# All of kf in the x loop as one 512-column piece a chunk, with qf, uq and vf behind the loop

### What does this kernel compute?

```python
h = _rmsnorm(x, mix_norm_g) @ w_in
c_q, c_kv, k_rope, q_f, k_f, v_f, f_logit = split(h)     # 384, 256, 32, 512, 512, 512, 8 columns
q = (_rmsnorm(c_q, cq_g) @ w_uq)                         # uq; MLA attention, with uk and uv from c_kv
log_f = log_sigmoid(f_logit + f_bias); cum = cumsum(log_f, axis=1)
s = q_f @ k_f.T * HD ** -0.5 + cum_q - cum_k             # forgetting attention (FOX)
o_fox = softmax(causal(s)) @ v_f
```

### What was edited?

kf0 and kf1, 256 columns each, become one gemm kf of 512 columns, all of whose pieces run in the x loop. The ckvf take moves ahead of the last kf piece. The steps behind the loop are listed anew: qf, uq and vf pieces stand between the steps of the statistics, forget and cum, where kf1 pieces stood. Two slot regions (kf first) now end with kf's last piece.

```diff
--- before.py
+++ after.py
@@ -46,19 +46,19 @@
 LAST_GROUP = len(FF_GROUPS) - 1
 
 
-GEMMS = {"ckvf": (CKVF, KD, 1), "cq": (Q_LORA, KD, 2), "kf0": (256, KD, 2), "kf1": (256, KD, 4), "qf": (512, KD, 2),
+GEMMS = {"ckvf": (CKVF, KD, 1), "cq": (Q_LORA, KD, 2), "kf": (HALF, KD, 2), "qf": (512, KD, 2),
          "vf": (512, KD, 2), "uq": (768, 3, 1), "uk": (512, CKV, 2), "uv": (512, CKV, 2), "mk": (512, KD, 2),
          "mv": (512, KD, 2), "wof": (1024, PAIRS, 1), "mq": (512, KD, 2)}
 for _h in range(2):
     GEMMS |= {f"wom{_h}": (HALF, PAIRS, 2), f"mo{_h}": (HALF, H_MEM, 2), f"down{_h}": (HALF, D_FF // P, 2)}
 for _j, (_f0, _w) in enumerate(FF_GROUPS):
     GEMMS[f"gate{_j}"] = GEMMS[f"up{_j}"] = (SIDES * _w, KD, 1)
-TOKEN_GEMMS = ("ckvf", "kf0", "kf1", "vf", "uk", "uv", "mk", "mv")
+TOKEN_GEMMS = ("ckvf", "kf", "vf", "uk", "uv", "mk", "mv")
 MEM_SLABS = 2
 
 
 RESULTS = {"ckvf": [(("ckvf", t), ("DVE",)) for t in range(NT)], "cq": [(("cq",), ("DVE",))],
-           "kf0": [(("kf", p), ("DVE",)) for p in (0, 1)], "kf1": [(("kf", p), ("DVE",)) for p in (2, 3)],
+           "kf": [(("kf", p), ("DVE",)) for p in range(PAIRS)],
            "vf": [(("vf", t), ("DVE" if t % 2 else "ACT",)) for t in range(NT)], "qf": [(("qf",), ("ACT",))],
            "uq": [(("uq",), ("ACT",))], "uk": [(("uk", p), ("DVE",)) for p in range(PAIRS)],
            "uv": [(("uv", t), ("DVE" if t % 2 else "ACT",)) for t in range(NT)],
@@ -86,12 +86,11 @@
 
 STEPS = [("warm",)]
 for _k in range(KD):
-    STEPS += [("x", _k)] + gemm("ckvf", _k, _k + 1) + (gemm("kf0", _k - 1, _k) if _k else [])
-STEPS += gemm("kf0", KD - 1) + take("ckvf") + [("masks",)] + gemm("cq", 0, 4) + [("x stats",)] + gemm("cq", 4) + take("cq")
-STEPS += [("ckvT", 0), ("ckvT", 1), ("cqT",)] + gemm("kf1", 0, 2) + [("x row",), ("cq sum",)] + take("kf0") + gemm("kf1", 2, 3)
-STEPS += [("forget",)] + gemm("kf1", 3, 6) + [("forget log",)] + gemm("uq")
-STEPS += gemm("qf", 0, 4) + [("forget halves",)] + take("uq") + gemm("qf", 4) + take("qf") + gemm("kf1", 6, 7) + [("qfT",)]
-STEPS += [("cum",)] + gemm("kf1", 7) + [("qnT",), ("qrT",)] + gemm("vf", 0, 1) + take("kf1") + gemm("vf", 1, 2) + [("mem", 0)]
+    STEPS += [("x", _k)] + gemm("ckvf", _k, _k + 1) + (gemm("kf", _k - 1, _k) if _k else [])
+STEPS += take("ckvf") + gemm("kf", KD - 1) + [("masks",)] + gemm("cq", 0, 4) + [("x stats",)] + gemm("cq", 4) + take("cq")
+STEPS += [("ckvT", 0), ("ckvT", 1), ("cqT",)] + gemm("qf", 0, 4) + [("x row",), ("cq sum",)] + gemm("qf", 4) + take("kf") + take("qf")
+STEPS += gemm("uq") + [("forget",)] + gemm("vf", 0, 1) + take("uq") + [("forget log",), ("qfT",), ("qnT",), ("forget halves",)]
+STEPS += gemm("vf", 1, 2) + [("cum",), ("qrT",), ("mem", 0)]
 STEPS += gemm("vf", 2, 3) + [("S", FOX, 0), ("exp", FOX, 0)] + gemm("vf", 3, 4) + [("mem", 1)] + gemm("vf", 4, 5) + [("S", FOX, 1)]
 STEPS += [("PT", FOX, 0), ("PT", FOX, 1), ("exp", FOX, 1)] + gemm("vf", 5) + take("vf") + gemm("uk", 0, 1) + [("krT",), ("ckv row",)]
 STEPS += attend(FOX, 0) + [("PT", FOX, 2)] + attend(FOX, 1) + [("PT", FOX, 3)] + gemm("uk", 1) + attend(FOX, 2) + attend(FOX, 3)
@@ -224,7 +223,7 @@
 TABLE = {"sel": 2 * PAIRS, "before": NT, "first_after": NT, "after": NT, "rope_own": 2 * ROPE, "f_bias": NH, "rope": 2 * NT * ROPE}
 TABLE_AT = {g: sum(list(TABLE.values())[:i]) for i, g in enumerate(TABLE)}
 TABLES = sum(TABLE.values())
-GAIN_OF = {"ckvf": "mix", "vf": "mix", "kf0": "mix", "kf1": "mix", "uk": "ckv", "uv": "ckv", "mk": "memkv", "mv": "memkv"}
+GAIN_OF = {"ckvf": "mix", "vf": "mix", "kf": "mix", "uk": "ckv", "uv": "ckv", "mk": "memkv", "mv": "memkv"}
 
 
 X_DONE = STEPS.index(("x", KD - 1))
@@ -262,12 +261,12 @@
 SPLIT_COUNT = [sum(not direct(m) for m in range(n + 1)) for n in range(NP)]
 
 
-PARTED = ("ckvf", "kf0")
+PARTED = ("ckvf", "kf")
 
 
 REGIONS = [("raw", i, None, None) for i in range(RAW)]
 REGIONS += [("nat first", 0, None, ("gemm", "ckvf", KD - 1))]
-REGIONS += [("kf first", i, None, ("gemm", ("kf0", "kf1")[i], KD - 1)) for i in range(2)]
+REGIONS += [("kf first", i, None, ("gemm", "kf", KD - 1)) for i in range(2)]
 REGIONS += [("ckv first", i, None, ("ckvT", i)) for i in range(CKV)]
 REGIONS += [("km first", i, None, ("gemm", "uk", CKV - 1)) for i in range(2)]
 REGIONS += [("x raw", i, ("x", 2 * i + 1), ("gemm", ("vf", "uv")[i // 2], (KD, CKV)[i // 2] - 1)) for i in range(4)]
@@ -626,8 +625,8 @@
                 sp.dma_start(x_raw[:, k, :], a["xt"][k]).then_inc(x_loaded[k], 16)
                 load_piece("ckvf", k)
                 if k:
-                    load_piece("kf0", k - 1)
-            load_piece("kf0", KD - 1)
+                    load_piece("kf", k - 1)
+            load_piece("kf", KD - 1)
             sp.dma_start(tables[:, :], a["tables"]).then_inc(tables_loaded, 16)
             for slab in SLABS:
                 if slab[0] not in PARTED:
@@ -717,7 +716,7 @@
                     link(power(st(QC_SUM), st(QC_SUM)))
                     link(pool.tensor_tensor(st(QC_RSTD), st(QC_SUM), st(X_RSTD + 4), ALU.mult))
                     pool.tensor_scalar(st(QC_RSTD), st(QC_RSTD), -MLA_SCALE, None, ALU.mult).then_inc(q_factors, 1)
-                elif kind == "take" and step[1] == "kf1":
+                elif kind == "take" and step[1] == "kf":
                     pool.wait_ge(*taken(("kf", PAIRS - 1), "DVE"))
                     pool.dma_start(resid[:, :], a["x_rows"]).then_inc(resid_loaded, 16)
                 elif kind == "mem":
@@ -1040,7 +1039,7 @@
                     elif name == "cq":
                         src = full(("cq",))
                         dve.tensor_copy(cq_nat[:, :], src[:, 0:192]).then_inc(read(("cq",), "DVE"), 1)
-                    elif name in ("kf0", "kf1"):
+                    elif name == "kf":
                         dve.wait_ge(*taken(("x row",), "ACT"))
                         for key, _ in RESULTS[name]:
                             src = full(key)
@@ -1325,7 +1324,7 @@
                         mm = product(bank[use[key][0]][:, 0:WIDTH[n]], (src[:, i, 0, ts], src[:, i, 1, ts]), halves(n), first, last)
                         if last:
                             mm.then_inc(full(key), 1)
-                elif name in ("kf0", "kf1", "uk"):
+                elif name in ("kf", "uk"):
                     src = ckv_t if name == "uk" else xt
                     for c, key in enumerate(keys):
                         cs = slice(c * P, (c + 1) * P)
@@ -1615,7 +1614,7 @@
         heads = range(4 * s, 4 * s + 4)
         uq_sides.append(np.concatenate([uq[:, h, :HD] for h in heads]
                                        + [uq[:, 4 * s + i, HD:] for i in range(4)], axis=1))
-    out = {"ckvf": chunks(np.concatenate([ckv, kr, f], axis=1)), "kf0": chunks(kf[:, :256]), "kf1": chunks(kf[:, 256:]),
+    out = {"ckvf": chunks(np.concatenate([ckv, kr, f], axis=1)), "kf": chunks(kf),
            "vf": chunks(vf), "uk": chunks(flat(ukv[:, :, 0])), "uv": chunks(flat(ukv[:, :, 1])),
            "mk": chunks(flat(mkv[:, :, 0])), "mv": chunks(flat(mkv[:, :, 1])),
            "cq": sided(cq, every, halved(192)), "qf": sided(qf, every, halved(256)),
```

### What did one profiled run look like?

One profiled execution on the slowest core, in us unless ns is written; L12 is line 12 of the kernel. 1 busy time (PEld: TensorE's weight loads), 2 busy tenths in 40 slices (PEclk: granted clock), 3 DMA queues, 4 the chain that ended last, 5 costly groups with the idle time before them and its releaser, 6 DMA issues.

```text
span 221.5 us, 4380 instructions; the slowest of 8 cores (219.3 to 221.5 us)
## 1 busy us (share of the span) xinstructions
PE 209.9 (95%) x1382; PEld 144.5 (65%) x1382; DVE 88.5 (40%) x163; ACT 77.6 (35%) x157; POOL 39.0 (18%) x61
## 2 busy tenths in 40 slices
PE   6599999999999999999999999999999999999980
PEld 2499987866886788866499777775333334466860
DVE  2589945674682835546356263212101001010101
ACT  2768633644664554326335222221030110400001
POOL 7699902410041500010100201000000000000000
PEclk9889999999999999999999999999999999999996
DMA  4999999999999999362999999999999999999401
GB/s 94 281 288 306 310 331 338 336 348 324 311 334 324 325 317 304 119 209 81 347 317 312 292 335 325 353 334 305 310 300 336 319 351 340 338 311 337 169 0 47
DMA packets 20821, 62.90 MB, mean 284 GB/s; under 512 B 2496, under 2 KB 4928, under 8 KB 20800
## 3 DMA queue, kind: packets, MB, share of 16 engines
q1 hardware_dynamic: 20624, 62.11, 86.8%
q0 software_dynamic: 176, 0.52, 0.8%
HBM read 62.36 MB, written 0.26 MB: 283 GB/s over the span
## 4 chain that ended last, share of the span: by engine, by line
PE 92%; DMA 2%; ACT 1%; issue 1%; DVE 1%; SPq 0%; DVEq 0%; ACTq 0%
PE bank L1285 37%; PE bank L1277 15%; PE bank L1279 14%; PE bank L1278 14%; PE bank L1292 5%; DMA first_nat<-in_w 2%; PE bank L1511 2%; PE bank L1482 2%; PE bank L1570 1%; PE bank L1477 1%; PE bank L1299 1%; PE bank L1554 0%; PE bank L1389 0%; PE bank L1456 0%; ACT mv L835 0%
## 5 line engine op out<-in xcount | busy, mean ns | idle before, releaser
L996 DVE SCALAR_TENSOR_TENSOR w_halves<-w_raw,gains,w_halves 128x512 fp32r<-128x512 f32 (+2 forms) x37 | 27.4, 757 | 20.0 <-ACT w_halves L768 19.7
L768 ACT ACTIVATE w_halves<-w_raw,gains 128x512 fp32r<-128x512 f32 (+2 forms) x37 | 22.9, 634 | 11.8 <-PE bank L1279 11.7
L1277 PE MATMUL bank<-w_halves,xt 128*128 128x296 f32 (+1 forms) x64 | 23.1, 361 | 2.4 <-DVE w_halves L996 2.4
L1278 PE MATMUL bank<-w_halves,xt 128*128 128x296 f32 (+1 forms) x64 | 22.7, 355 | 0.0
L1279 PE MATMUL bank<-w_halves,xt 128*128 128x296 f32 (+1 forms) x64 | 22.6, 354 | 0.0
L653 POOL TENSOR_TENSOR stat<-stat,neg_half 128x1 f32<-128x1 f32 (+3 forms) x8 | 5.8, 720 | 89.8 <-DVE stat L1241 36.4
L1277 PEld LDWEIGHTS bank<-w_halves,xt 128*128 128x128 f32 x64 | 12.7, 198 | 4.7 <-issue 3.3
L1116 DVE SCALAR_TENSOR_TENSOR hidden<-bank,stat,silu 128x512 f32<-128x512 f32 (+1 forms) x3 | 2.1, 706 | 33.7 <-PE bank L1285 33.7
L1285 PE MATMUL bank<-w_raw,h_t 128*64 128x512 f32 (+1 forms) x64 | 14.2, 574 | 0.0
L1278 PEld LDWEIGHTS bank<-w_halves,xt 128*128 128x128 f32 x64 | 12.7, 199 | 1.4
L1279 PEld LDWEIGHTS bank<-w_halves,xt 128*128 128x128 f32 x64 | 12.7, 199 | 1.3
(11 more groups left out here) (281 smaller groups left out, 406.9 us busy)
## 6 DMA issues: line engine op xcount, KB each, us to landing
w_raw<-in_w SPq DMA_DIRECT2D x49, 512.0 KB, 16.1
late_x<-in_w SPq DMA_DIRECT2D x19, 512.0 KB, 9.2
w_raw<-in_w SPq DMA_DIRECT2D x10, 384.0 KB, 12.9
x_raw<-in_xt SPq DMA_DIRECT2D x8, 256.0 KB, 6.5
late_km<-in_w SPq DMA_DIRECT2D x4, 512.0 KB, 12.1
late_vm<-in_w SPq DMA_DIRECT2D x4, 512.0 KB, 13.8
first_x_raw<-in_w SPq DMA_DIRECT2D x3, 512.0 KB, 17.4
late_mem<-in_w SPq DMA_DIRECT2D x3, 512.0 KB, 11.0
```

The source lines that it names most:

```text
L768: act.activation(halves(n)[0], raw(n), ACT.Copy, scale=gains[:, g:g + 1]).then_inc(w_hi, 1)
L996: dve.scalar_tensor_tensor(lo, raw(n), gains[:, g:g + 1], hi.bitcast(F32), ALU.mult, ALU.subtract).then_inc(w_lo, 1)
L1277: pe.matmul(dst, lhs[0], rhs[0], start=first, stop=False, skip_group_check=True)
L1278: pe.matmul(dst, lhs[0], rhs[1], start=False, stop=False, skip_group_check=True)
```

### What were the times without the change?

| | before |
|---|---|
| time, median of 3 runs (lowest, highest) | 225.81 us (222.41, 243.72) |
| profiled execution: its time, span of its slowest core | 223.06 us, 221.5 us |
| spans of the 8 cores; granted TensorE clock | 219.3 to 221.5 us; 0.983 to 0.996 |
| TensorE busy | 209.9 us (95%) |
| VectorE, ScalarE, GpSimd busy | 88.5, 77.6, 39.0 us |
| DMA | 62.90 MB, mean 284 GB/s |

### What happened to the run time?

New time over old: 1.0407, so slower.

| | before | after |
|---|---|---|
| time, median | 223.52 us (8 runs) | 245.16 us (8 runs) |
| undisturbed runs of after | | 231.2 and 232.78 us |
| ratio of the undisturbed runs, 95% interval | | 1.0407 (1.0348 to 1.0465) |

The change made the kernel 4.1% slower, about 9 us.

The account below looks back on a forecast made before the run. TensorE was taken to bound the kernel; 11.2 us later cq and an 11.2 us shorter stage cancel, thinner filler likeliest stalls 0.5 us. Against a before median of 225.8 us it predicted 225.2 us, range 221.5 to 229.5.

Parts of the forecast that it names:

- Moved, not removed: Start of cq: eight pieces move into the x loop, cq starts 11.2 us later, the stage behind is 11.2 us shorter.
- Thin filler: Behind the x row: 9.1 us of filler against about 9.1 us of VectorE and ScalarE work; stalls 0 to 1.5 us, likeliest 0.5.
- the wait ahead of cq: TensorE before the first cq product, expected at about 45.7 us: no wait there was counted in the forecast time.
- arrive near 43 us: Weights for the splits of vf 0 to 2, behind some 12 MB in the stream, land near 43 us by GB/s.
- the strongest way to slower: Late vf 0 to 2 weights delay the ckvf take and x row; TensorE idles about 5 us: 231 us.
- Its clock may drop: After TensorE idles about 5 us for late vf weights, its clock may drop as around the first wait; within the 231 us.
- A slab stall is absorbed by the DMA's idle stretch: Weight stream: an earlier or later slab stall costs nothing, as the DMA idles at 90 to 105 us.

### Why was the prediction wrong?

The forecast was no change, 225.2 us within 221.5 to 229.5. The kernel took 231.2 and 232.8 us, 4.1% more than before.

**Main cause.** VectorE and ScalarE split the weights of vf 0, 1 and 2 ahead of the take of ckvf (the copies that free its PSUM banks), and these weights come from memory behind those of cq, qf, uq and the memory tokens. ScalarE stood 15.2 us until the first slab had landed at about 45.1 us; the take, which frees the bank that cq needs, ran at 48.1; TensorE idled 4.2 to 5.3 us and then worked at half clock, for 6 to 10 us on cores 2, 3, 4, 6 and 7. With nothing altered but the DMA order (vf's first slabs ahead of cq's) the kernel took 224.2 us, 1.004 times the kernel before. So the late weights explain nearly all of it.

**A condition that neither the forecast nor the experiments isolate.** A late take stops cq only because the wider kf holds all four banks beside ckvf's four. Before, two banks were still unused and cq took one of them without waiting for the take. This follows from the code's bank assignment and from the start of cq in the trace; what late weights would cost with a free bank was not run.

**The sum by parts, each from a run.** From 223.4 us before to 224.2 us with the weights in time: about 1 us for the new order itself (the ratio, 1.0011 to 1.0072, allows 0.2 to 1.6 us). To 228.5 us with the weights late but TensorE kept busy with zeros: 4.3 us for the late start. To some 232 us for the change as it was made: about 3.5 us for the clock.

**Moved, not removed: right.** It was said that the eight moved pieces delay cq by 11.2 us and shorten the stage behind by as much. With the weights in time, cq started at 44.60 us on core 5, where it had started at 33.39: 11.2 us, and the time within 0.4% of before.

**Thin filler, 0 to 1.5 us, likeliest 0.5: right.** With the weights in time the cumulative sum's product (cum) waited 0.3 us; what the rest of the 1 us is, was not traced. The margin is as thin as was said: with five splits (3.6 us of VectorE) put into that stage instead of ahead of the take, TensorE waited 2.3 us, lost about 1.4 us more to a half clock behind the wait, and the kernel took 226.2 us.

**The step that failed: the wait ahead of cq was put at nothing, as the weights of vf would "arrive near 43 us".** The right mechanism was named, as the strongest way to slower and with 231 us, but the forecast left it out of its sum and gave everything slower by over 2% a chance of 0.16. Three terms were mis-sized. First, the landing: counting bytes until the total passes what stands ahead of a slab gave 43 us for weights of which the first slab landed at 45.1 us (core 4). Many slabs were under way at once (this one landed 19.1 us after its issue), so bytes that had arrived were partly those of slabs behind it; that this is the reason fits the rows but was not tested by itself. Second, nothing was added for what follows the landing: three splits on ScalarE, the last of them again on VectorE, and the first copy of the take, 3.6 us from 45.1 to cq at 48.7. Third, the forecast expected TensorE at cq at 45.7 us, from the slowest core of before (34.48 and 11.2); the other cores had started cq at 32.2 to 33.4 us, and core 4 was free at 43.4 us. With its own 43 and 45.7 us and the 3.6 us of steps the forecast would have had a wait of 0.9 us; the later landing adds 2.1 us and the earlier TensorE 2.3 us, which gives the 5.3 us of core 4.

**"Its clock may drop": right, and worth about 3.5 us.** With zeros multiplied in the gap, and the real work at least as late as before, the kernel took 228.5 us instead of some 232. On core 4 the stretch from the first cq product to the first qf product took 9.7 us at half clock (48.69 to 58.36), against 5.3 us at full clock on core 5 with the weights in time (44.60 to 49.85). The Trainium skill (TensorE: Matmul & The Clock Gate, HAM oscillation) describes waits for a DMA after which the products that follow run cold, at half clock. This trace agrees, with 0.50 behind a 5.3 us wait; the wait here was for a bank, and through the take and the splits for a DMA.

**"A slab stall is absorbed by the DMA's idle stretch": beside the point.** The DMA had a share near 1.00 up to 50 us in both kernels. It was the moment at which one slab landed that cost time, not the DMA's idle time.

### What carries over to other kernels?

When a piece of work moves earlier, whatever follows it in a look-ahead queue (work that an engine prepares for a later step; here the splits of the next gemm) moves earlier too: check when its data land, and which small step behind it in an in-order queue another engine needs. When a result takes more PSUM banks for longer, check who now has to wait for a bank that was free before. The order of the weight stream has to follow the order in which weights are first touched, here by the splits, and not the order in which TensorE uses them. Price a landing by the issue-to-landing time of such slabs and add all steps up to the waiting engine; add the clock's loss to every TensorE wait of several microseconds.

### What was not expected of the hardware?

How long half clock lasts behind the same wait varies between cores with the same work. On core 4 the granted clock was 0.50 in every window from 48 to 58 us. Core 5 of the same execution, after a wait of 4.8 us, had a mean of 0.88 from 50 to 55 us and 1.00 after, and its span was 226.3 us against 228.5 to 230.1 us on cores 2, 3, 4, 6 and 7. Its window from 50 to 55 us:

```profile
50.00:55.00 5.00, 5.00 (x48) 3.79 (x44) 2.81 (x9) 1.90 (x7) 1.32 (x2) 0.88 0.73 234
```

Behind the 2.3 us wait that the five moved splits caused, the same holds: the granted clock fell to 0.50 on core 5 and stayed at 1.00 on core 6, whose span was 222.5 us against 223.6 us.

Even products of zeros kept the clock up: with 4.5 us of them filling the wait it stayed at 1.00 from 40 to 60 us on core 5.
